# The first tile's h rows in PSUM for the sample's first expert rows

## The diff under test

For the sample's first layer (`FIRST_STAYS`) the second tile's h is turned into banks 0 and 1 and copied back as before; the first tile's is turned into banks 2 and 3 and is read there by the first 128 products. The prompt's second mix (`NARROW`), with which these rows ride, keeps off banks 2 and 3 until those products are done: its norm and its key transposes use banks 0 and 1, its attention turns all probabilities through a part of bank 1 and not through banks 2 and 3 in turn, and retention waits for the 128th product before it takes bank 2.

```diff
-    for name in ("out_mm", "row_T", "hrow"):
+    for name in ("out_mm", "row_T"):
         n[name] = 2 * nt
+    n["hrow"] = 2
...
+FIRST_STAYS = {m: m == ("s", 0) for m in MIXES}
+NARROW = {m: m == ("p", 1) for m in MIXES}
...
-            def norm_bank(q):
-                return ps[2 + q % 2]
+            narrow = NARROW[tag, l]
+
+            def norm_bank(k, q):
+                return ps[(0 if narrow and k == 0 else 2) + q % 2]
+
+            def first_rows_done(eng):
+
+                if narrow:
+                    eng.wait_ge(sem("u_used"), before("s", 0, "u_used") + P)
...
-                        ins = nc.tensor.transpose(ps[3][:, P * z:P * (z + 1)], ZT[:, K_NA + z, 0:P], ident)
+                        ins = nc.tensor.transpose(ps[0 if narrow else 3][:, P * z:P * (z + 1)], ZT[:, K_NA + z, 0:P], ident)
...
+            def na_turned_bank(m):
+                return ps[1][:, 256:256 + SW] if narrow else ps[2 + m % 2][:, 0:SW]
+
+            def pe_na_turn(pe, m):
+                if 0 <= m < NU:
+                    pe.wait_ge(sem("na_prob"), at("na_prob", m + 1))
+                    if narrow and m:
+
+                        pe.wait_ge(sem("na_PT"), at("na_PT", m))
+                    elif m >= 2:
+                        pe.wait_ge(sem("na_PT"), at("na_PT", m - 1))
+                    for j in range(NJ):
+                        ins = nc.tensor.transpose(na_turned_bank(m)[:, P * j:P * (j + 1)], Sx[m % 2][:, P * j:P * (j + 1)],
+                                                  ident)
+                    ins.then_inc(sem("na_turned"), 1)
...
+                if not narrow:
+                    pe_na_turn(pe, n - 2)
                 m = n - 3
...
                     ins.then_inc(sem("na_values"), 1)
+                if narrow:
+                    pe_na_turn(pe, n - 2)
...
+                first_rows_done(pe)
                 for t in range(nt):
                     for z in range(4):
                         ins = nc.tensor.transpose(ps[2 + t][:, P * z:P * (z + 1)], ZT[:, V_RT + z, P * t:P * (t + 1)], ident)
...
-                for t in range(nt):
+                for t in reversed(range(nt)) if FIRST_STAYS[tag, l] else range(nt):
                     for hh in range(2):
-                        n = 2 * t + hh
-                        if ROWS_STAY[tag, l]:
+                        if sample:
                             bank = ps[2 * (1 - t) + hh]
                         else:
                             bank = ps[2 + hh]
-                        if n >= 2 and not ROWS_STAY[tag, l]:
-                            pe.wait_ge(sem("hrow"), at("hrow", n - 1))
...
-                for n in range(0 if ROWS_STAY[tag, l] else 2 * nt):
-                    t, hh = divmod(n, 2)
-                    act.wait_ge(sem("row_T"), at("row_T", 2 * t + 2))
+                for hh in range(0 if ROWS_STAY[tag, l] else 2):
+                    t = nt - 1
+                    act.wait_ge(sem("row_T"), at("row_T", 2))
...
-                return split(pair[1 - t][:, :]) if stays else tile_cols(hT, t)
+                return split(pair[1 - t][:, :]) if stays or (first_stays and t == 0) else tile_cols(hT, t)
...
-                eng.wait_ge(sem("row_T" if stays else "hrow"), at("row_T" if stays else "hrow", 2 * t + 2))
+                if stays or (first_stays and t == 0):
+                    eng.wait_ge(sem("row_T"), at("row_T", 4 if first_stays else 2 * t + 2))
+                else:
+                    eng.wait_ge(sem("hrow"), at("hrow", 2))
```

More of the change, by code:

```diff
@@ L534, in pe_norm @@
                         for i in range(4):
-                            ins = nc.tensor.transpose(norm_bank(q)[:, P * i:P * (i + 1)],
+                            ins = nc.tensor.transpose(norm_bank(k, q)[:, P * i:P * (i + 1)],
                                                       xnorm(t)[:, P * (4 * hh + i):P * (4 * hh + i + 1)], ident)
@@ L553, in evict @@
                             ins = nc.scalar.activation(hT[:, kk, P * (t0 + t):P * (t0 + t + 1)],
-                                                       norm_bank(q)[:, P * i:P * (i + 1)],
+                                                       norm_bank(k, q)[:, P * i:P * (i + 1)],
                                                        ACT.Identity, bias=modT[:, l, j + kk, seq:seq + 1],
@@ L730, in act_na_start @@
                 else:
-                    todo = [(vtok[:, 0, :], 1), (ktok0, 3)]
+                    todo = [(vtok[:, 0, :], 1), (ktok0, 0 if narrow else 3)]
                 for i, (dst, bank) in enumerate(todo):
@@ L783, in act_na_step @@
                     return
+                if narrow:
+                    act_na_out(act, n)
                 if n < NU:
@@ L793, in act_na_step, with act_na_out @@
                         act.wait_ge(sem("na_values"), at("na_values", m - 1))
-                    nc.scalar.activation(PT[m % 2].rearrange("p j q -> p (j q)"), ps[2 + m % 2][:, 0:SW],
+                    nc.scalar.activation(PT[m % 2].rearrange("p j q -> p (j q)"), na_turned_bank(m),
                                          ACT.Copy).then_inc(sem("na_PT"), 1)
+                if not narrow:
+                    act_na_out(act, n)
+            def act_na_out(act, n):
                 first = 2 * nt + 3
@@ L1773, in act_select @@
                                                  ps[2 * ((h - 1) % 2) + s][:, 0:T], ACT.Copy).then_inc(sem("score_act"), 1)
-                for n in range(0 if ROWS_STAY[tag, l] else 2 * nt):
-                    t, hh = divmod(n, 2)
-                    act.wait_ge(sem("row_T"), at("row_T", 2 * t + 2))
+                for hh in range(0 if ROWS_STAY[tag, l] else 2):
+                    t = nt - 1
+                    act.wait_ge(sem("row_T"), at("row_T", 2))
                     ins = nc.scalar.activation(hT[:, 4 * hh:4 * hh + 4, P * (t0 + t):P * (t0 + t + 1)],
-                                               ps[2 + hh][:, :].rearrange("p (k d) -> p k d", k=4), ACT.Copy)
+                                               ps[(0 if sample else 2) + hh][:, :].rearrange("p (k d) -> p k d", k=4), ACT.Copy)
                     ins.then_inc(sem("hrow"), 1)
@@ L1860, in experts @@
             rowbuf = [arena[:, BUF + D * b:BUF + D * (b + 1)] if b < OWN else area(D * (b - OWN), D) for b in range(NB)]
-            stays = ROWS_STAY[tag, l]
+            stays, first_stays = ROWS_STAY[tag, l], FIRST_STAYS[tag, l]
             def tile_rows(t):
-                return split(pair[1 - t][:, :]) if stays else tile_cols(hT, t)
+                return split(pair[1 - t][:, :]) if stays or (first_stays and t == 0) else tile_cols(hT, t)
             def tile_rows_ready(eng, t):
-                eng.wait_ge(sem("row_T" if stays else "hrow"), at("row_T" if stays else "hrow", 2 * t + 2))
+                if stays or (first_stays and t == 0):
+                    eng.wait_ge(sem("row_T"), at("row_T", 4 if first_stays else 2 * t + 2))
+                else:
+                    eng.wait_ge(sem("hrow"), at("hrow", 2))
             def tile_cols(v, t):
```

## The computation

```python
def peer(h, wq, keys, u, v):
    ...
        q = (xb @ wq).reshape(n, PEER_HEADS, 2, PEER_DK // 2)
        s = jnp.einsum('nhpd,hpkd->nhpk', q, keys)
        ts, ti = lax.top_k(s, PEER_TOPK)
        ...
        act = gelu(jnp.einsum('nkd,nd->nk', u[eidx], xb)) * g
        return jnp.einsum('nk,nkd->nd', act, v[eidx])

def trunk_layer(x, mod, p, ctx):
    h = layer_norm(x) * (1.0 + sc_a) + sh_a
    t, new_ctx = token_mix(h, p, ctx)
    x = layer_norm(DEEPNORM_ALPHA * x + gt_a * t, p['ln_a_g'], p['ln_a_b'])
    h = layer_norm(x) * (1.0 + sc_f) + sh_f
    f = peer(h, p['peer_wq'], p['peer_keys'], p['peer_u'], p['peer_v'])
    return layer_norm(DEEPNORM_ALPHA * x + gt_f * f, p['ln_f_g'], p['ln_f_b']), new_ctx
```

## Where the time went without the edit

| what | value |
|---|---|
| median of three runs (lowest to highest) | 3772.29 us (3770.48 to 3777.56) |
| the profiled execution's own time | 3774.4 us |
| its span in the trace | 3772.6 us |
| TensorE matmuls busy | 2592.6 us (69%) |
| VectorE busy | 2376.7 us (63%) |
| GpSimd busy | 1681.0 us (45%) |
| ScalarE busy | 657.9 us (17%) |
| chain that ended last | PE 29%, DMA 25%, VectorE 24%, GpSimd 10%, issue 8%, ScalarE 3% |
| DMA | 1077.15 MB, mean 286 GB/s |

### One profiled run, no edit

How to read it: one execution, slowest core, us unless ns; L and a number is a source line. 1 busy time by engine, 2 the same in 40 slices (tenths; PEclk the granted TensorE clock), 3 DMA queues, 4 the chain that set the end, 5 groups by cost and what they waited for, 6 DMA issues and landing times.

```text
span 3772.6 us, 51895 instructions
## 1 busy us (share of the span) xinstructions
PE 2592.6 (69%) x20591; PEld 1669.0 (44%) x20591; DVE 2376.7 (63%) x5572; ACT 657.9 (17%) x1772; POOL 1681.0 (45%) x1716
## 2 busy tenths in 40 slices
PE   7889778568886256655776877865878723665765
PEld 5669556457764232221543435654777520000000
DVE  1442388788677976545643326888876798767541
ACT  1321211232102122112111111213211121011000
POOL 2000323423443466655566524251335346777774
PEclk8899889679998677775888988985998865666568
DMA  8866567636797789996789977692559869999997
GB/s 323 323 219 226 124 242 252 250 108 194 302 360 258 250 294 341 355 336 243 269 279 366 378 289 193 213 341 81 183 206 385 299 262 348 409 409 409 409 409 283
DMA packets 345907, 1077.15 MB, mean 286 GB/s; under 512 B 29818, under 2 KB 34208, under 8 KB 345536
## 3 DMA queue, kind: packets, MB, share of 16 engines
q0 software_dynamic: 230464, 829.27, 60.8%
q1 hardware_dynamic: 115200, 244.55, 17.7%
HBM read 1070.03 MB, written 3.67 MB: 285 GB/s over the span
## 4 chain that ended last, share of the span: by engine, by line
PE 29%; DMA 25%; DVE 24%; POOL 10%; issue 8%; ACT 3%; DVEq 0%; SPq 0%; ACTq 0%; POOLq 0%
DMA arena<-in_peer_v,arena 18%; POOL arena L2089 9%; PE pair L598 6%; DVE arena L2146 5%; PE row_sum L2227 4%; DVE row_sum L2159 4%; DMA arena<-in_peer_u,arena 3%; PE pair L1617 2%; DMA ring<-in_w_in 2%; PE pair L1602 2%; PE pair L1310 1%; DVE arena L1919 1%; PE row_sum L398 1%; PE pair L1272 1%; PE pair L1632 1%
## 5 line engine op out<-in xcount | busy, mean ns | idle before, releaser
L2089 POOL DMA_INDIRECT arena<-in_peer_u,arena x768 | 775.3, 1009 | 962.0 <-DVE arena L2146 736.3
L2227 PE MATMUL row_sum<-arena 128*32 128x512 f32 x2048 | 716.6, 822 | 571.5 <-DMA arena<-in_peer_v,arena 389.0
L2089 POOL DMA_INDIRECT arena<-in_peer_v,arena x768 | 795.3, 1036 | 534.1 <-PE row_sum L2227 240.4
L2146 DVE CUSTOM_DVE_ANT_1 arena<-arena,hT 128x1024 f32<-128x1024 f32 x512 | 621.9, 1223 | 243.1 <-DMA arena<-in_peer_u,arena 237.6
L2227 PEld LDWEIGHTS row_sum<-arena 128*32 128x32 f32 x2048 | 92.6, 125 | 1096.5 <-DMA arena<-in_peer_v,arena 616.6
L598 PE MATMUL pair<-hT,ring 128*128 128x256 f32 (+1 forms) x2240 | 459.2, 369 | 123.9 <-DVE arena L624 66.5
L598 PEld LDWEIGHTS pair<-hT,ring 128*128 128x128 f32 x2240 | 395.6, 218 | 212.8 <-DVE arena L624 68.9
L2146 DVE CUSTOM_DVE_ANT_0 arena<-arena,pair 128x1024 f32<-128x1024 f32 x256 | 310.2, 1219 | 191.9 <-DMA arena<-in_peer_u,arena 190.6
L2159 DVE SCALAR_TENSOR_TENSOR row_sum<-arena,row_sum 128x1024 f32<-128x1024 f32 x254 | 326.9, 1287 | 53.2 <-DMA arena<-in_peer_v,arena 44.6
L1602 PE MATMUL pair<-hT,ring 128*128 128x256 f32 (+1 forms) x1280 | 250.4, 359 | 20.8 <-DMA ring<-in_w_in 20.8
L1602 PEld LDWEIGHTS pair<-hT,ring 128*128 128x128 f32 x1280 | 221.2, 207 | 69.3 <-issue 24.7
(11 more groups left out here) (349 smaller groups left out, 3900.2 us busy)
## 6 DMA issues: line engine op xcount, KB each, us to landing
ring<-in_w_in SPq DMA_DIRECT2D x52, 2048.0 KB, 16.9
ring<-in_w_mod SPq DMA_DIRECT2D x12, 2048.0 KB, 8.5
arena<-in_w_mod SPq DMA_DIRECT2D x12, 2048.0 KB, 10.5
ring<-in_w_br SPq DMA_DIRECT2D x11, 2048.0 KB, 14.7
arena<-in_w_in SPq DMA_DIRECT2D x8, 2048.0 KB, 8.2
ring<-in_w_out SPq DMA_DIRECT2D x7, 2048.0 KB, 13.9
ring<-in_peer_wq SPq DMA_DIRECT2D x7, 2048.0 KB, 8.9
arena<-in_peer_u,arena POOLq DMA_INDIRECT x768, 7.3
```

What stands on the lines that cost most here:

```text
L2089: pool.indirect_dma_start(rowbuf[i % NB], None, v_rows if which else u_rows, bass.IndirectOffsetOnAxis(ap=offset, axis=0))\
L2146: nc.vector.tensor_tensor_reduce(row, row, tile_rows(t), 1.0, 0.0, ALU.mult, ALU.add, row_dot[t][:, k:k + 1]).then_inc(sem("u_used"), 1)
L2227: return nc.tensor.matmul(row_acc[c][32 * g:32 * g + 32, :], strip[n % 2][:, g, :], row[:, 512 * c:512 * (c + 1)], start=(n == 0), stop=(n ...
```

## Timing with the edit

Run time went down by 0.54%.

The kernel after takes 3759.32 us (median of 8 runs, 3750.37 to 3766.95) where the kernel before takes 3778.44 us on the same chip (8 runs, 3770.48 to 3789.48). The ratio is 0.9946, 95% interval 0.9928 to 0.9963: 19 us less. The profiled execution has a span of 3759.4 us.

What follows compares the result with a forecast made beforehand. The prediction took the chain of gather issues, transfers and uses through eight row buffers as the bound. 20 us off long issues, a third returning, left 13 us net, plus 1 us at the start: 3758 us, range 3739 to 3773.

Steps and rivals of the forecast that it cites:

- What bounds the stretch: About 1240 to 1700 us: VectorE products with two SBUF operands hold up GpSimd's gather issues, 1139 and 1117 against 951 and 939 ns.
- the chain through the eight row buffers: First tile's gathers: issue, transfer, use, next issue; only time on this chain counts, since GpSimd isn't full.
- How much of it comes back: On the chain, about a third of 20 us returns as longer transfers or waits for the projection: 13 us net.
- the long ones: Some 23 single issues of 1.3 to 2.0 us, between 1327 and 1655 us; at 0.95 us each they give back 20 us.
- the 41 us of busy time: First tile's stretch: some 230 gathers at 0.18 us each, returned to GpSimd, counted only where on the chain.
- The prompt's attention: Prompt's second mix: small price; slower case, one bank and earlier gathers delay eight heads some 1.5 us each, 3784 us.
- the single bank for turned probabilities: Prompt's second attention: waits only for what the values matmul waits for anyway, so a small price.
- retention's wait for the 128th product: Prompt's second mix: the wait for row 128 should be met by then, so a small price.
- The start: Start of the first tile's rows: two ACT copies and their waits leave, 1 us.

## Looking back

### Why the prediction was right in its time and where it missed

**What bounds the stretch: right.** The forecast was that VectorE's product with two SBUF operands holds GpSimd's gathers up, and that this lies on the chain through the eight row buffers. The main cause of the measured gain is this hold-up. With h read in SBUF and everything else as in the kernel after, the issues of the stretch averaged 1134 and 1172 ns again, the ratio to before was 1.0004 (0.9987 to 1.0021) and 0.9993 (0.9975 to 1.0010) in two series against 0.9946 and 0.9949 for the kernel after, and the prompt's projection, 389.2 and 389.8 us after, lasted 402.1 and 401.5 us. With half of the first tile's products in SBUF it lasted 398.6 us. The projection is shorter because TensorE, which also adds up the gathered rows, waits less for them: from its first load to its last, 85.1 and 85.3 us for rows of v with h in SBUF, 74.1 and 75.7 us in the kernel after, 10 of the 12 us.

The timeline shows the hold-up one by one (start us, length us, what, idle before). GpSimd and then VectorE in the second trace of the kernel before:

```profile
1577.60 0.94 POOL L2089 DMA_INDIRECT arena<-in_peer_u,arena  x1 [0.31 <-issue]
...
1591.36 1.88 POOL L2089 DMA_INDIRECT arena<-in_peer_u,arena  x1 [0.73 <-DVE arena L2146]
...
1594.90 1.91 POOL L2089 DMA_INDIRECT arena<-in_peer_u,arena  x1 [0.30 <-issue]
```

```profile
1577.74 1.23 DVE L2146 CUSTOM_DVE_ANT_1 arena<-arena,hT 128x1024 f32<-128x1024 f32 x1 [1.89 <-DMA arena<-in_peer_u,arena]
...
1591.21 1.22 DVE L2146 CUSTOM_DVE_ANT_1 arena<-arena,hT 128x1024 f32<-128x1024 f32 x1
...
1594.78 1.22 DVE L2146 CUSTOM_DVE_ANT_1 arena<-arena,hT 128x1024 f32<-128x1024 f32 x1
```

The issues at 1591.36 and 1594.90 us began inside a product and ended 0.8 us after the product's end: they waited for it to finish. The one at 1577.60 us began 0.14 us before a product and kept its 0.94 us. In the second trace of the kernel after, an issue that begins inside a product from PSUM isn't held (GpSimd, then VectorE):

```profile
1568.17 0.94 POOL L2118 DMA_INDIRECT arena<-in_peer_u,arena  x1 [0.73 <-DVE arena L2175]
```

```profile
1568.02 1.21 DVE L2175 CUSTOM_DVE_ANT_0 arena<-arena,pair 128x1024 f32<-128x1024 f32 x1
```

The whole stretch shows the same. In the two traces of the kernel before, from 1250 to 1640 us, 163 issues began 0.04 us or more inside a product with two SBUF operands; each ended 0.8 us or more after that product's end, and 128 of them 0.80 to 0.83 us after it. In the two traces of the kernel after, 154 began 0.05 us or more inside a product with h in PSUM, and took 0.93 to 0.95 us.

The Trainium skill, page "SBUF — State Buffer", section "Who interferes with whom", says that a VectorE instruction with two SBUF inputs contends with a GpSimd instruction that reads SBUF, that one with at most one SBUF input, outside VectorE's two-port modes, does not, and its section "Summary: rules for kernel authors" that the second of the two to issue blocks until the first is through.
**How much of it comes back: right in size, only in part by the way forecast.** Some 20 us were to leave the chain and a third to return as longer transfers and waits for the projection, 13 us net. The two kernels that differ in nothing but where h lies (with its two copies) differ by 12.3 us in the projection (401.8 against 389.5, means of two traces); in the one series that has both, the medians of their whole runs are 16.9 us apart (3773.92 and 3757.07 us). But more left the chain and more came back. The chain's shares by line, 1327 to 1640 us, in the second trace of the kernel before, then in the kernel after:

```profile
by line: DMA arena<-in_peer_v,arena 32.1%; POOL arena L2089 20.8%; PE pair L598 13.8%; PE row_sum L2227 11.2%; issue 9.2%; DVE arena L2146 4.3%; DVE arena L1945 1.0%; DVE arena L1938 0.8%; DVE arena L1919 0.8%; PE pair L752 0.8%; DVE arena 
```

```profile
by line: DMA arena<-in_peer_v,arena 30.2%; PE pair L608 15.2%; DVE arena L2175 11.8%; PE row_sum L2256 11.7%; POOL arena L2118 10.4%; issue 7.8%; DVE arena L1948 1.6%; DVE arena L1942 1.5%; DVE arena L634 0.9%; DVE arena L1974 0.7%; DVE are
```

Of 313 us, GpSimd's issues fall from 65 to 33 us, while VectorE's products rise from 13 to 37 us. These windows are equal in length, so what falls has to be made up by something. From the projection's first load to its last it isn't so, and there, between the two kernels that differ in where h lies, GpSimd's issues on the chain fall from 68 and 72 us to 31 and 27 us; VectorE's products rise from 48 and 49 to 70 and 71 us, and the projection's matmuls from 40 and 42 to 48 and 47 us. The transfers of v's rows, 107 and 94 us with h in SBUF and 95 and 100 us in the kernel after, show no rise. So the issues on the chain lost some 42 us, not the 20 that were forecast for the long ones, since the chain now goes over VectorE's products in places where it went over issues. The 6 us at the projection are of the kind that was forecast and longer transfers didn't come; most of what came back is at VectorE, which has to select the next experts and multiply in the same time and for which the forecast had no term. That 13 us came out all the same is partly luck: what left and what returned were both put too low.

**That position counts and not busy time: right.** The forecast took only the long issues on the chain, not the 41 us of busy time that GpSimd gets back. With 162 ns of other work put before each of 222 gathers, 36.0 us in all, GpSimd was busier than in the kernel before, and the projection grew by only 5 us. On the chain these clears had 8 us of the projection, while the 23 long issues of the kernel before were 20 us longer on it than undisturbed ones.

**The prompt's attention: the step that failed.** The forecast held the single bank for turned probabilities for a small price, since it waits for what the values' matmul waits for anyway. It had no term for the new order that goes with it, in which TensorE takes the values before it turns the next probabilities and ScalarE copies a finished pair of heads out before its next exponential. This order has a gain. With the order alone in the kernel before the projection lasted 402.7 us against 409.2 and 408.3 us: 6 us that the sum lacked. TensorE's values had stood 8.7 us behind ScalarE's copies, and those waits are gone. How much of these 6 us reaches the end isn't settled: the ratio with the order alone was 0.9987 (0.9971 to 1.0004), which holds both all of it and nothing. The old order with only one bank wasn't tried, nor the one bank apart from the order. The other price, retention's wait for the 128th product, was nothing, as forecast: ahead of its first transposes TensorE stood 0.8 to 1.7 us in the two traces of the kernel before and 1.7 us in those of the kernel after, and not for VectorE.

**The start: mis-sized.** Dropping two ScalarE copies was put at 1 us. From the first copy of h to the projection's first load it was 29.9 us in both traces of the kernel before, and 27.2 us in both of the kernel after: 2.7 us. With all four copies kept but the two tiles turned into different banks it was 28.9 and 28.8 us, so the dropped copies are worth 1.6 to 1.7 us of it; the rest came with the banks and order of the transposes, which no longer wait for the copies.

**The sum.** Forecast: 13 and 1, together 14 us. Measured: 19 us between the medians, of which the projection shows 19.3 us (means of two traces of each kernel): 12.3 us of hold-up and 7 us that stay with h in SBUF, of which the order gives 6. With the 2.7 us of the start that would be 22 us; from the first copy of the sample's h to that of the prompt's, a mix later, the traces show 1046.9 and 1041.3 us before, 1028.0 and 1022.0 us after, 19 us on average with 5 to 6 us of scatter, so some 3 us are lost in the scatter or given back behind the projection. That the predicted 3758 us and the measured 3759.32 us lie closer than the terms do is luck: the gain was 5 us larger than forecast, and the forecast started from a median of 3772.29 us where the comparison's own runs of the kernel before have 3778.44 us.

### What to carry to other kernels

Where GpSimd issues gathers while VectorE works on two SBUF operands, look in the timeline for issues that end a fixed time after the product does (0.8 us here) and not a fixed time after their own start (0.94 us here). Here, where they stood on the chain, moving one operand to PSUM paid, though the VectorE instruction itself got no shorter. A change in mean issue time doesn't give the gain: look which of the long issues lie on the chain, and what will be waited for once they are short. And where a change reorders an in-order engine to fit a smaller buffer, count the waits that the new order removes, not only those that it adds.

### What the runs showed of the hardware

Who begins first decides, to within some 0.03 us, how long the gather's issue takes: one that began 0.14 us before a product with two SBUF operands kept its 0.94 us, those that began 0.12 to 0.15 us into one took 1.88 and 1.91 us. In both traces of the kernel before, the 9 issues that began in the first 0.03 us of such a product also kept 0.93 to 0.94 us, and all that began 0.04 us or more into one were held. The product loses nothing either way: 1.20 to 1.24 us where it began during an issue.
